# Attention values ahead of the gates for tile 1 and the sample, and cached keys ahead of query weights in the load queue

## The chip, the cores and the metric
The kernel runs on one core of one Trainium2 chip. The metric is the device time of one execution in microseconds. Times inside an execution count from the first instruction of its profile.

## The reference
One inference step of one layer. 256 frames of a new stream (two tiles of 128 rows, `first` and `second`, here tile 0 and tile 1) and the next 16 frames of eight running streams (one tile of 128 rows, `sample`) go through the same weights:
```
proj = rmsnorm(x) @ w_in                 # q, k, v of two branches, an indexer, 2 x 1024 gates
oA   = softmax(top-k keys of branch A) @ vA    # the sample also sees 128 cached keys per stream
oB   = softmax(band of branch B + bias) @ vB   # likewise
x    = x + (sigmoid(gA) * (oA @ w_br_a) + sigmoid(gB) * (oB @ w_br_b)) @ w_out
x    = x + peer(rmsnorm(x))              # 8 heads x 16 experts per row, out of 16384
```
`peer` multiplies a row with `w_pq` (the query weights), scores the result against two sets of 128 keys, takes 16 experts per head, and needs for each of a row's 128 experts one row of `peer_u` (a dot product with the row) and one row of `peer_v` (a weighted sum).

## The kernel before, in words
**Stages.** Tile 0 is projected, attended and merged first. Then VectorE runs 384 dot products with gathered rows of `peer_u` (L1716, 128 rows for each of the three tiles) and 128 weighted sums with rows of `peer_v` for the sample (L1721). GpSimd gathers these rows by indirect DMA (L704) into a ring of six. Everything of tile 1 and of the sample (projection, attention, merge, output, routing) is laid beside these rows. For tiles 0 and 1 the weighted sums are done as a dense product: a matrix of weights is built (`dense_weights`), and in the last stage TensorE multiplies it with all 128 blocks of `peer_v` (L1337), which the load queue streams in.

**What sets the order.** Each engine has its instructions in one written order. The unit is a step of four rows: piece by piece of tile 1 and of the sample has a step number in `SECOND_AT` and `SAMPLE_AT` (L100 to L106), in `QUERY` (L111) and in `ROUTE` (L123), in halves of a step. Every engine walks through the steps and, at each half step, sends the pieces that are due, in the order of a list (L1326 for TensorE, L993 for ScalarE, L1707 for VectorE). A step number fixes only the order on an engine; the time follows from the waits. On VectorE the pieces stand between the rows: after two rows the pieces of that half step follow.

**Pieces that the change touches.** `score_b`, `soft_b` and `values_b` are the scores, the softmax and the product with the values of branch B (`_a` of branch A); `gates` are four products of 8 matmuls (two instructions each) with a quarter of the gate weights, each copied out of one bank by ScalarE through a sigmoid (L779); `branch` are the two products with `w_br_a` and `w_br_b` (L1200), which VectorE multiplies by the gates a step later (L1565 for tile 1, L1568 for the sample). The bank of tile 1's gates (`accumA`) is also that of its values, and likewise `accumB` for the sample, so a gate product waits until the bank has been copied out, and so does the product with the values (L1051 to L1058, L1153 to L1156). ScalarE copies out transposes (L737) and gates, and takes the exponentials of a softmax (L828), after which VectorE normalizes (L1550, L1551). Softmax B of tile 1 overwrites the probabilities of branch A and so waits until TensorE has transposed them (L1533). Before the sample's index scores VectorE clears `qm`, which lies on the transposed rows that tile 1's gates read, and waits for all four of those products (L1474).

**The load queue.** SyncE issues the loads of weights and of the cache in a written order (L524 on). From tile 1 on there are two weight slots, so a quarter of the weights waits until the one before it in its slot has been used: gate 2 for gate 0, gate 3 for gate 1, `br_a` for gate 2, `br_b` for gate 3. A wait of SyncE holds up everything behind it. Cached keys and values come in pairs of heads, `k` 0 to 3 and `v` 0 to 3 of branch A, 4 to 7 of branch B, into two slots each; `k` n waits until the keys n - 2 have been transposed, and `v` 6 and 7 go into slots of the keys 6 and 7. Before `br_a` of the sample SyncE waits for all four of its gate products, since its `x` is loaded over the transposed rows that they read (L585).

Of the kernel before, what the change touches and what calls it, by code (L numbers as in the profile page):

```python
# [73 lines left out]
class Lane:  # L74


    def __init__(self, name, group, t, hT, qT, kT, keys, values, ikT, iqT, oT, merged, merge_tmp, mergedT, gates, h2T,
# [15 lines left out]
                heads_b=61, score_b=[70], soft_b=71, values_b=[87, 87, 87, 87], gates=[62, 71, 80, 98], branch=[91, 105],  # L93
                merge=112, out=[114, 121], scale=130, h2=131, late=78, centroids=48.5, h_late=24)
# [4 lines left out]
LATE_NORM = [p + 1.5 for p in LATE_PROJ]  # L99
SECOND_AT = dict(index_heads=5, index=6, heads_a=7, select=7.5, score_a=[8], soft_a=9.5, values_a=[12.5, 13, 13, 13.5],  # L100
                 heads_b=11.5, score_b=[12], soft_b=13, values_b=[15.5, 16, 16, 16.5],
                 gates=[10, 11, 14, 14.5], branch=[17, 18.5], merge=20, out=[20.5, 22], scale=24, h2=24.5)
SAMPLE_AT = dict(index_heads=5.5, heads_a=12, index=16.5, select=21, score_a=[21.5, 22.5, 23.5, 24], soft_a=26,
                 values_a=[27.5, 28, 28.5, 29.5], heads_b=26.5, score_b=[29.5, 31, 32.5, 34], soft_b=36.5,
                 values_b=[39.5, 40, 40, 40.5], gates=[33, 34.5, 36, 36.5], branch=[42, 43.5], merge=45, out=[46, 47.5],
                 scale=49, h2=50)  # L106
AT = dict(first=FIRST_AT, second=SECOND_AT, sample=SAMPLE_AT)


FIRST = -9  # L110
QUERY = dict(first=[-8, -4, -3, -2], second=[25, 27, 29, 31], sample=[50.5, 53, 54, 56.5])  # L111


def query_at(lane, n, part, lag=0):
# [4 lines left out]
def route_at(first, last=3):  # L119
    return [first + 0.5 * n for n in range(6)] + [first + last]  # L120
# [1 line left out]

ROUTE = [[[-7, -7, -5, -5, -3, -3, 0]] + [route_at(2, 4), route_at(6), route_at(12.5)],  # L123
         [route_at(m) for m in (27.5, 31, 34.5, 42)],
         [route_at(m) for m in (53, 57.5, 75, 80)]]


DENSE = [(35, 44, 1.8), (64.5, 65, 4)]
# [16 lines left out]
def build(nc, i, o):  # L145

    with ExitStack() as ctx:
# [274 lines left out]
        def to(G, name):  # L422
            return S(f"{G.name}_{name}")
# [29 lines left out]
        def _(sp):  # L453
            def weights(owner, name):

                n = load_index(owner, name)
                slot = LOADS[n][2]
                earlier = [k for k in range(n) if LOADS[k][2] == slot]
                if earlier:
                    signalled, value = last_use(earlier[-1])  # L460
                    sp.wait_ge(S(signalled), value)
                sp.dma_start(slot_weights(owner, name), weights_dram(name)).then_inc(S(f"weights_in{slot}"), 16)
# [99 lines left out]
            cache_load("v", 0)  # L562
            cache_load("v", 1)
            cache_load("k", 2)
            weights("second", "pq0")
            cache_load("k", 3)
            weights("second", "pq1")
            cache_load("k", 4)
            cache_load("k", 5)
# [6 lines left out]
            cache_load("k", 6)  # L576
            weights("sample", "gate0")
            cache_load("k", 7)
            for name in ("gate1", "gate2", "gate3"):
                weights("sample", name)  # L580
                if name == "gate1":
                    cache_load("v", 6)
                    cache_load("v", 7)

            sp.wait_ge(to(C, "gate_done"), 4)  # L585
            x_load(SAMPLE)
# [417 lines left out]
        def _(pe):  # L1004
# [39 lines left out]
            def gates(L):  # L1044
                for n, at in enumerate(AT[L.name]["gates"]):
                    yield at
                    if L is A:
                        bank = [sumB, sumB, sumA, sumA][n]
                        pe.wait_ge(*[(to(GF, "group_copied"), 6), (to(A, "gate_copied"), 1), (to(A, "attended"), 1),
                                     (to(A, "gate_copied"), 3)][n])  # L1050
                    elif L is B:  # L1051
                        bank = sumA
                        pe.wait_ge(*[(to(GL, "group_copied"), 13), (to(B, "gate_copied"), 1), (to(B, "attended"), 1),
                                     (to(B, "gate_copied"), 3)][n])
                    else:
                        bank = sumB
                        pe.wait_ge(*[(to(C, "attended"), 1), (to(C, "gate_copied"), 1), (to(C, "gate_copied"), 2),
                                     (to(C, "gate_copied"), 3)][n])  # L1058
                    weights_wait(pe, L.name, f"gate{n}")
                    for c in range(DC):  # L1060
                        ins = pe.matmul(bank, L.hT[:, c, :], slot_weights(L.name, f"gate{n}")[:, c, :],
                                        start=c == 0, stop=c == DC - 1)
                    ins.then_inc(to(L, "gate_done"), 1)
# [83 lines left out]
            def values(L, br):  # L1147
# [3 lines left out]
                if L is A:  # L1151
                    pe.wait_ge(*[(to(GF, "group_copied"), 7), (to(A, "gate_copied"), 2)][br])
                elif L is B:  # L1153
                    pe.wait_ge(to(B, "gate_copied"), [2, 4][br])
                else:
                    pe.wait_ge(*[(to(GL, "group_copied"), 14), (to(C, "gate_copied"), 4)][br])  # L1156
                for hp in range(PAIRS):
                    yield AT[L.name]["values_" + "ab"[br]][hp]

# [197 lines left out]
        def _(v):  # L1357
# [104 lines left out]
            def attention(L):  # L1462
# [49 lines left out]
                for br in range(2):  # L1512
# [32 lines left out]
                                 name + "_logits_read" if k == len(kinds) - 1 else "dve_step")  # L1545
                    step(v.tensor_reduce(rowmax[:, :], pr, AX, ALU.max))
                    step(v.tensor_scalar(rowmax[:, :], rowmax[:, :], -1.0, None, ALU.mult), name + "_rowmax_ready")
                    yield at["soft_" + ab] + (3 if L is A or (L is C and br) else 2)
                    v.wait_ge(to(L, "exp_done"), HEADS * (br + 1))
                    step(v.reciprocal(rowinv[:, :], rowsum[:, :]))  # L1550
                    step(v.tensor_tensor(pr, pr, rowinv[:, :].unsqueeze(2).to_broadcast([P, HEADS, n]), ALU.mult),  # L1551
# [224 lines left out]
```

## Time and profile before

| what | value |
|---|---|
| median of 3 runs | 1351.16 us (1348.49 to 1354.15) |
| the profiled execution | 1357.94 us |
| its span | 1356.1 us |
| mean granted TensorE clock | 0.89 |
| TensorE busy | 1100.9 us (81%) |
| VectorE busy | 967.6 us (71%) |
| GpSimd busy | 670.9 us (49%) |
| moved by DMA | 460.64 MB, mean 340 GB/s |

In the rows, PE is TensorE (PEld its weight loads), DVE is VectorE, ACT is ScalarE, POOL is GpSimd, and SPq is the load queue of SyncE. L12 is line 12 of the kernel. In a row of the timeline the brackets give how long the engine stood idle before it, and what it then waited for. A granted clock of 1 is 2.4 GHz, 0.5 is 1.2 GHz.

### The profile page before, as it was taken

The numbers are of one execution on the slowest core, as the hardware profiler recorded it, in microseconds if no ns is written. First come the engines' busy times: TensorE is split into PE (matmuls) and PEld (weight loads), VectorE is DVE, ScalarE is ACT, GpSimd is POOL, SyncE is SP. The second block draws the span as 40 slices with busy tenths as digits, with TensorE's granted clock in tenths as the row PEclk, the third lists the DMA queues.
The fourth block names the chain that finished last, engine by engine and source line by source line (L and its number), as shares of the span: only waits on it lengthen the run. The fifth ranks groups of instructions, "written<-read, shape, count | busy, mean of one in ns | idle before, by whom it ended". The sixth has DMA issues, their size and how long they took to land. (4 is left out here: it accounts for less than half of the span.)

```text
span 1356.1 us, 13047 instructions
## 1 busy us (share of the span) xinstructions
PE 1100.9 (81%) x4321; PEld 733.4 (54%) x4321; DVE 967.6 (71%) x2135; ACT 308.5 (23%) x844; POOL 670.9 (49%) x570
## 2 busy tenths in 40 slices
PE   6898898996677378667566743779999999999998
PEld 3444583443344377325346732656666666666665
DVE  2631069999778589948888997998865666666666
ACT  2142122222311132121354464970000000000000
POOL 2110036557375455545665566565574454444452
PEclk9889899998798589786678865779999999999999
DMA  9975569969999979989998888779999999999998
GB/s 332 341 297 207 206 232 359 350 217 365 343 357 383 366 275 378 385 326 324 331 367 300 307 282 289 234 224 394 405 409 409 410 409 409 409 409 409 410 406 324
DMA packets 167348, 460.64 MB, mean 340 GB/s; under 512 B 14912, under 2 KB 36848, under 8 KB 167024
## 3 DMA queue, kind: packets, MB, share of 16 engines
q0 software_dynamic: 74784, 271.66, 53.7%
q1 hardware_dynamic: 92496, 188.14, 37.3%
q8 instruction: 34, 0.56, 0.2%
q14 instruction: 34, 0.28, 0.1%
HBM read 453.41 MB, written 6.34 MB: 339 GB/s over the span
## 5 line engine op out<-in xcount | busy, mean ns | idle before, releaser
L704 POOL DMA_INDIRECT rows_ring<-in_peer_u,expert x384 | 498.5, 1298 | 388.7 <-DVE dots L1716 286.5
L1716 DVE CUSTOM_DVE_ANT_0 rows_ring<-rows_ring,arena 128x1024 f32<-128x1024 f32 x384 | 458.6, 1223 | 99.5 <-DMA rows_ring<-in_peer_u,expert 96.5
L1337 PE MATMUL wide<-ring,arena 128*128 128x512 f32 x1024 | 441.6, 594 | 0.7 <-issue 0.7
L1337 PEld LDWEIGHTS wide<-ring,arena 128*128 128x128 f32 x1024 | 302.4, 295 | 139.5 <-issue 3.5
L1721 DVE SCALAR_TENSOR_TENSOR x<-rows_ring,dots,x 128x1024 f32<-128x1024 f32 x128 | 164.4, 1284 | 96.3 <-DMA rows_ring<-in_peer_v,expert 95.8
L704 POOL DMA_INDIRECT rows_ring<-in_peer_v,expert x128 | 128.6, 1005 | 135.2 <-DVE x L1721 123.6
L1015 PE MATMUL transB<-ident,arena 128*128 128x128 f32 x165 | 32.9, 329 | 48.5 <-DMA arena<-in_cache_a_k 18.5
L1015 PEld LDWEIGHTS transB<-ident,arena 128*128 128x128 f32 x165 | 22.1, 165 | 57.3 <-ACT arena L737 20.7
L1322 PE MATMUL accumA<-arena,hot 128*128 128x128 f32 x128 | 23.9, 345 | 34.6 <-issue 23.6
L737 ACT ACTIVATE arena<-transB 128x512 f32<-128x512 f32 (+2 forms) x44 | 24.7, 565 | 115.2 <-PE transB L1015 95.2
L1040 PE MATMUL accumA<-ring,arena 128*128 128x512 f32 (+1 forms) x96 | 41.4, 591 | 4.7 <-DMA ring<-in_w_in 3.5
L619 POOL TENSOR_SCALAR ssx<-ssx 128x1 f32<-128x1 f32 x6 | 2.5, 411 | 80.4 <-ACT rows_ring L725 72.5
L1322 PE MATMUL transA<-arena,hot 128*128 128x128 f32 x128 | 24.4, 351 | 21.5 <-issue 19.8
L1322 PEld LDWEIGHTS accumA<-arena,hot 128*128 128x128 f32 x128 | 21.0, 248 | 38.3 <-issue 38.3
L981 ACT ACTIVATE arena<-arena,turned 128x128 f32<-128x128 bf16 x128 | 41.5, 398 | 0.0
L1287 PE MATMUL wide<-arena 128*128 128x128 f32 x320 | 40.5, 291 | 0.8 <-ACT arena L737 0.8
L1287 PEld LDWEIGHTS wide<-arena 128*128 128x128 f32 x320 | 40.0, 208 | 1.1 <-issue 1.1
L978 ACT ACTIVATE hot<-iota,turned 128x128 f32<-128x128 f32 x128 | 40.5, 390 | 0.0
L1040 PE MATMUL accumA<-arena 128*128 128x512 f32 x80 | 38.2, 634 | 2.7 <-ACT accumA L768 1.9
L1703 DVE TENSOR_SCALAR gain<-iota,turned 128x128 f32<-128x128 f32 x128 | 35.8, 362 | 5.1 <-PE accumA L1322 3.5
L1322 PE MATMUL accumA<-gain,hot 128*128 128x128 f32 x128 | 27.5, 382 | 14.3 <-ACT hot L985 14.3
L1015 PE MATMUL transA<-ident,arena 128*128 128x128 f32 x94 | 18.3, 320 | 24.6 <-DVE arena L1364 8.1
(304 smaller groups left out, 1441.8 us busy)
## 6 DMA issues: line engine op xcount, KB each, us to landing
ring<-in_peer_v SPq DMA_DIRECT2D x128, 512.0 KB, 6.8
arena<-in_w_in SPq DMA_DIRECT2D x15, 2048.0 KB, 15.1
ring<-in_w_in SPq DMA_DIRECT2D x9, 2048.0 KB
arena<-in_w_pq SPq DMA_DIRECT2D x7, 2048.0 KB, 14.1
ring<-in_w_pq SPq DMA_DIRECT2D x5, 2048.0 KB
arena<-in_w_out SPq DMA_DIRECT2D x4, 2048.0 KB, 10.5
arena<-in_w_br_a SPq DMA_DIRECT2D x3, 2048.0 KB, 9.7
ring<-in_w_br_b SPq DMA_DIRECT2D x3, 2048.0 KB
```

The costliest lines, as they stand in the source:

```text
L704: pool.indirect_dma_start(rowbuf[:, n % ROWS, :], None, u_rows if n < U_ROWS else v_rows, index).then_inc(S(f"rows{n % ROWS}"), 16)
L737: ins = act.activation(dst, src, ACT.Copy)
L978: act.activation(hot2[:, n % 2, j * P:j * P + P], iota[:, :], ACT.Abs, bias=turned[:, 1, tok:tok + 1]).then_inc(S("apart"), 1)
L981: ins = act.activation(hot1[0][:, g % 2, j * P:j * P + P], both[:, g % 2, 0, :, j], ACT.Copy, scale=turned[:, 2, tok:tok + 1])
L1015: ins = pe.transpose(L.trans[n % count][:, m * P:m * P + P], src, ident[:, :])
L1040: ins = pe.matmul(accum[u % 2][:, 0:GROUPS[g][2]], L.hT[:, c, :], slot_weights(G.name, name)[:, c, :], start=c == 0, stop=c == DC - 1)
L1287: ins = pe.matmul(L.query_banks[k % 2][:, 0:P], slot_weights(L.name, f"pq{q}")[:, c, k * P:k * P + P], L.h2T[:, c, :], start=c == 0, stop= ...
L1322: ins = pe.matmul(built[(g + 1) % 2][:, j * P:j * P + P], hot2[:, n % 2, j * P:j * P + P], hot1[t][:, n % 2, j * P:j * P + P], start=True, ...
L1337: return pe.matmul(wide[:, 2 * t + half, :], dense[t][:, :, b], vblock[:, b % VBLOCKS, half * 512:half * 512 + 512], start=b == 0, stop=b ...
L1703: ins = v.tensor_scalar(hot1[t][:, n % 2, j * P:j * P + P], iota[:, :], turned[:, 0, tok:tok + 1], turned[:, 2, tok:tok + 1], ALU.is_equal ...
L1716: v.tensor_tensor_reduce(row, row, h2[:, t, :], 1.0, 0.0, ALU.mult, ALU.add, dots[:, t, k:k + 1]).then_inc(S("row_used"), 1)
L1721: v.scalar_tensor_tensor(out=x1[:, SAMPLE, :], in0=row, scalar=dots[:, SAMPLE, k:k + 1], in1=x1[:, SAMPLE, :], op0=ALU.mult, op1=ALU.add). ...
```

## The change
Tile 1: gate product 1 moves from step 11 to 13.5, behind the product with the values of branch A, which now waits for one copied gate, not two. Sample: gates 0 to 3 move from 33, 34.5, 36, 36.5 to 36.5, 40, 41, 42; gates 1 to 3 come after the product with the values of branch B, which waits for one copied gate, not four, and moves from 39.5 to 38. Scores and softmax B of the sample move up by half a step to a step, the second part of that softmax from three steps behind its first to two; branches, merge, output, norm and queries move back by half a step to one. Load queue: keys 3 ahead of the query weights `pq0` of tile 1, and values 6 and 7 ahead of gates 1 to 3 of the sample.
```
-                 gates=[10, 11, 14, 14.5], branch=[17, 18.5], merge=20, ...
+                 gates=[10, 13.5, 14, 14.5], branch=[17, 18.5], merge=20, ...
 SAMPLE_AT = ...
-                 values_a=[27.5, 28, 28.5, 29.5], heads_b=26.5, score_b=[29.5, 31, 32.5, 34], soft_b=36.5,
-                 values_b=[39.5, 40, 40, 40.5], gates=[33, 34.5, 36, 36.5], branch=[42, 43.5], merge=45, out=[46, 47.5],
-                 scale=49, h2=50)
+                 values_a=[27.5, 28, 28.5, 29.5], heads_b=26.5, score_b=[29.5, 31, 32, 33], soft_b=35.5,
+                 values_b=[38, 38.5, 39, 39.5], gates=[36.5, 40, 41, 42], branch=[43, 44.5], merge=46, out=[46.5, 48],
+                 scale=49.5, h2=50.5)
-QUERY = dict(..., sample=[50.5, 53, 54, 56.5])
+QUERY = dict(..., sample=[51, 53, 54, 56.5])
-         [route_at(m) for m in (53, 57.5, 75, 80)]]
+         [route_at(m) for m in (53.5, 57.5, 75, 80)]]
 # the load queue
             cache_load("k", 2)
+            cache_load("k", 3)
             weights("second", "pq0")
-            cache_load("k", 3)
             weights("second", "pq1")
 ...
             cache_load("k", 7)
+            cache_load("v", 6)
+            cache_load("v", 7)
             for name in ("gate1", "gate2", "gate3"):
                 weights("sample", name)
-                if name == "gate1":
-                    cache_load("v", 6)
-                    cache_load("v", 7)
 # TensorE, gates(L): what product n waits for; L is B is tile 1, the last branch is the sample
-  (to(GL, "group_copied"), 13), (to(B, "gate_copied"), 1), (to(B, "attended"), 1), (to(B, "gate_copied"), 3)
+  (to(GL, "group_copied"), 13), (to(B, "attended"), 1), (to(B, "gate_copied"), 2), (to(B, "gate_copied"), 3)
-  (to(C, "attended"), 1), (to(C, "gate_copied"), 1), (to(C, "gate_copied"), 2), (to(C, "gate_copied"), 3)
+  (to(C, "attended"), 1), (to(C, "attended"), 2), (to(C, "gate_copied"), 2), (to(C, "gate_copied"), 3)
 # TensorE, values(L, br)
-                    pe.wait_ge(to(B, "gate_copied"), [2, 4][br])
+                    pe.wait_ge(to(B, "gate_copied"), [1, 4][br])
-                    pe.wait_ge(*[(to(GL, "group_copied"), 14), (to(C, "gate_copied"), 4)][br])
+                    pe.wait_ge(*[(to(GL, "group_copied"), 14), (to(C, "gate_copied"), 1)][br])
 # VectorE, attention(L): when the second part of a softmax is due
-                    yield at["soft_" + ab] + (3 if L is A or (L is C and br) else 2)
+                    yield at["soft_" + ab] + (3 if L is A else 2)
```

## Rows read from the trace of the kernel before

**Rows 1.** The page's first line.
```profile
span 1356.1 us, 13047 instructions
```
**Rows 2.** Busy time by stretch; last three columns granted TensorE clock, DMA share, GB/s.
```profile
core 0: us, PE busy (x) PEld busy (x) DVE busy (x) ACT busy (x) POOL busy (x), PEclk, DMA share, GB/s
500.00:600.00 100.00, 73.25 (x529) 51.57 (x528) 88.11 (x259) 20.26 (x39) 58.17 (x44) 0.87 1.04 379
614.00:631.00 17.00, 13.58 (x161) 11.83 (x161) 12.95 (x24) 2.39 (x4) 12.40 (x9) 0.50 0.92 319
1080.00:1350.00 270.00, 269.55 (x628) 184.65 (x626) 170.28 (x139) 0.23 (x1) 128.04 (x128) 1.00 1.01 402
```
**Rows 3.** VectorE's waits, 190 to 905: us in total, times, longest.
```profile
DVE rows_ring L1716 <- DMA rows_ring<-in_peer_u,expert: 49.0, 51, 5.5
...
DVE arena L1542 <- PE transA L1015: 6.7, 1, 6.7
```
**Rows 4.** Timeline, TensorE: gate product 1 of tile 1 (start, us, what).
```profile
323.73 8.96 PE L1061 MATMUL accumA<-ring,arena 128*128 128x512 f32 x16 [10.64 <-DMA ring<-in_w_in]
```
**Rows 5.** Timeline, ScalarE and VectorE: copy of gate 2 of tile 1, clearing of qm.
```profile
364.94 0.60 ACT L779 ACTIVATE arena<-accumA 128x512 f32<-128x512 f32 x1
...
375.05 1.98 DVE L1475 MEMSET arena<- 128x2304 f32 x1 [0.55 <-DVE arena L1470]
```
**Rows 6.** Timeline, TensorE and VectorE: keys 3, sample's scores A, first query products, their scores.
```profile
461.34 1.11 PE L1015 MATMUL transB<-ident,arena 128*128 128x128 f32 x4 [17.45 <-DMA arena<-in_cache_a_k]
...
469.25 2.29 DVE L1529 SCALAR_TENSOR_TENSOR arena<-wide,arena 128x2048 f32<-128x2048 f32 x1 [9.11 <-PE wide L1140]
...
472.83 3.75 PE L1287 MATMUL accumA<-arena 128*128 128x128 f32 x16 [0.78 <-ACT arena L737]
...
484.71 0.88 DVE L1597 MAX8 rtop<-arena 128x8 f32<-128x128 f32 x4 [3.64 <-ACT arena L893]
```
**Rows 7.** Load queue, 427 to 436: issues in time, then KB and us to landing.
```profile
427.21 6.33 SPq L462 DMA_DIRECT2D arena<-in_w_pq  x1
434.95 1.94 SPq L522 DMA_DIRECT2D arena<-in_cache_a_k  x1
...
arena<-in_w_pq SPq DMA_DIRECT2D x1, 2048.0 KB, 23.0
arena<-in_cache_a_k SPq DMA_DIRECT2D x1, 512.0 KB, 26.3
```
**Rows 8.** Load queue: gate 0 and keys 7 of the sample, the same columns.
```profile
531.37 2.93 SPq L522 DMA_DIRECT2D arena<-in_cache_b_k  x1
...
arena<-in_w_in SPq DMA_DIRECT2D x1, 2048.0 KB, 23.9
arena<-in_cache_b_k SPq DMA_DIRECT2D x1, 512.0 KB, 27.2
```
**Rows 9.** Timeline, VectorE: start and normalizing of the sample's softmax B.
```profile
570.05 2.48 DVE L1542 SCALAR_TENSOR_TENSOR arena<-wide,arena 128x1024 f32<-128x1024 f32 x2
...
612.09 0.20 DVE L1550 RECIPROCAL rowinv<-rowsum 128x8 f32<-128x8 f32 x1 [14.98 <-ACT arena L828]
```
**Rows 10.** TensorE's values B and branch A of the sample; loads of out0 and br_a.
```profile
614.68 1.11 PE L1015 MATMUL transB<-ident,arena 128*128 128x128 f32 x4 [8.60 <-DVE arena L1551]
...
630.89 9.00 PE L1200 MATMUL wide<-arena 128*128 128x512 f32 x16
...
arena<-in_w_out SPq DMA_DIRECT2D x1, 2048.0 KB, 13.1
arena<-in_w_br_a SPq DMA_DIRECT2D x1, 2048.0 KB, 9.7
```
**Rows 11.** Timeline, VectorE and TensorE: gating of branch A, first dense comparisons and product.
```profile
642.32 1.22 DVE L1568 TENSOR_TENSOR arena<-wide,arena 128x1024 f32<-128x1024 f32 x1
653.13 0.69 DVE L1695 TENSOR_TENSOR arena<-arena 128x1024 bf16<-128x1024 bf16 x1
655.93 2.05 PE L1322 MATMUL accumA<-arena,hot 128*128 128x128 f32 x8 [9.18 <-ACT arena L981]
665.91 0.68 DVE L1695 TENSOR_TENSOR arena<-arena 128x1024 bf16<-128x1024 bf16 x1
```

More of the change, by code:

```diff
@@ L101 @@
                  heads_b=11.5, score_b=[12], soft_b=13, values_b=[15.5, 16, 16, 16.5],
-                 gates=[10, 11, 14, 14.5], branch=[17, 18.5], merge=20, out=[20.5, 22], scale=24, h2=24.5)
+                 gates=[10, 13.5, 14, 14.5], branch=[17, 18.5], merge=20, out=[20.5, 22], scale=24, h2=24.5)
 SAMPLE_AT = dict(index_heads=5.5, heads_a=12, index=16.5, select=21, score_a=[21.5, 22.5, 23.5, 24], soft_a=26,
-                 values_a=[27.5, 28, 28.5, 29.5], heads_b=26.5, score_b=[29.5, 31, 32.5, 34], soft_b=36.5,
-                 values_b=[39.5, 40, 40, 40.5], gates=[33, 34.5, 36, 36.5], branch=[42, 43.5], merge=45, out=[46, 47.5],
-                 scale=49, h2=50)
+                 values_a=[27.5, 28, 28.5, 29.5], heads_b=26.5, score_b=[29.5, 31, 32, 33], soft_b=35.5,
+                 values_b=[38, 38.5, 39, 39.5], gates=[36.5, 40, 41, 42], branch=[43, 44.5], merge=46, out=[46.5, 48],
+                 scale=49.5, h2=50.5)
 AT = dict(first=FIRST_AT, second=SECOND_AT, sample=SAMPLE_AT)
 FIRST = -9
-QUERY = dict(first=[-8, -4, -3, -2], second=[25, 27, 29, 31], sample=[50.5, 53, 54, 56.5])
+QUERY = dict(first=[-8, -4, -3, -2], second=[25, 27, 29, 31], sample=[51, 53, 54, 56.5])
 def query_at(lane, n, part, lag=0):
@@ L1052, in gates @@
                         bank = sumA
-                        pe.wait_ge(*[(to(GL, "group_copied"), 13), (to(B, "gate_copied"), 1), (to(B, "attended"), 1),
+                        pe.wait_ge(*[(to(GL, "group_copied"), 13), (to(B, "attended"), 1), (to(B, "gate_copied"), 2),
                                      (to(B, "gate_copied"), 3)][n])
@@ L1056, in gates @@
                         bank = sumB
-                        pe.wait_ge(*[(to(C, "attended"), 1), (to(C, "gate_copied"), 1), (to(C, "gate_copied"), 2),
+                        pe.wait_ge(*[(to(C, "attended"), 1), (to(C, "attended"), 2), (to(C, "gate_copied"), 2),
                                      (to(C, "gate_copied"), 3)][n])
```

## The prediction
> **What bounds the kernel now.** The profiled execution took 1357.94 us, of which its span is 1356.1 [rows 1]; the median of the three runs shown is 1351.16, 6.8 lower. I sum against the profiled execution and carry the difference over to the median. 0.5% of the time, 6.8 us, is about what a measurement of this kernel can tell from no change.
>
> I read the stretches first, then who waited for whom on VectorE, then each of the places that the diff names. In the middle of the run VectorE is busy 88 of 100 us and the DMA engines are full (share 1.04); from 1080 to 1350 us TensorE is busy 269.55 of 270 us and the DMA share is 1.01 [rows 2]. So nothing in the diff makes the last stretch shorter: it can only start earlier or later. When it starts is set by how fast VectorE gets through its 384 rows, and beside rows that were late (49.0 us in 51 small pieces) VectorE lost its time at a few single waits: 6.7 us for tile 1's transposed probabilities, 9.1 us for the sample's scores, 15.0 us for its exponentials [rows 3, 6, 9]. The change is aimed at these three. VectorE takes its rows and its other work in one order, so a wait that is moved to another place costs the same there.
>
> **Tile 1.** Gate product 1 waited 10.64 us for its weights and ran 8.96 us, and the transposes of the probabilities stood behind it on TensorE [rows 4]. With values ahead of gate 1 the transposes need only probabilities that VectorE had finished long before, so the wait of 6.7 us goes. What is late next: ScalarE's copy of gate 1 moves from step 11.5 to 14, behind the exponentials of branch B, whose end at 364.94 is where the copy of gate 2 now begins [rows 5]. VectorE is 6.7 us earlier there, so copy 1 begins at 358.3. Gate product 2 needs that copy and gate product 3 the copy of gate 2 (one bank for all): 358.3 + 0.6 + 9.0 + 0.7 + 9.0 = 377.6. Behind product 3 waits VectorE itself: the clearing of qm (L1475) at 375.05 needs all four products, as qm lies on the transposed tile that they read [rows 5]. So VectorE gives the 6.7 us back and stands **2.5 us later** than before (bounds: 0 if the products run at full clock, 4 if their weights come late). The weights of gate 3, br_a and br_b are asked for later by the same chain; their cover is this wait.
>
> **The last cached keys of branch A.** TensorE waited 17.45 us for the fourth pair's keys, until 461.34, VectorE then until 469.25 [rows 6]. The keys were issued at 434.95 and landed 26.3 us later, behind 2 MB of query weights [rows 7]. Their issue waits for the third pair's buffer, so it stays at 435, plus the 2.5 us of tile 1. Landing without those weights is not in the trace; between 9.7 us (a load of four times the size in an empty queue, [rows 10]) and 26.3 I take 11, what was left to them after the weights had landed at 450.2 (23.0 us after their issue at 427.2). That gives 448.6, and with 7.9 us of scoring (461.34 to 469.25) 456.5, before VectorE asks at about 462.6: the 9.1 us go. If the keys still take 26.3, they stay.
> The query weights now follow the keys, issued at 439.5. For their landing I take the longest of the two loads here, 26.3 us, as they now carry the keys in front and stream beside rows: 465.8 (bounds 13.1, the output weights of [rows 10], and 33). The first query products began at 472.83 and VectorE had their scores at 484.71, after a wait of 3.64 [rows 6]. Everything behind shifts with them: 465.8 against 472.83 is **7.0 us earlier** at step 27.5, with tile 1's loss already in it.
>
> **The sample's second softmax.** Up to step 35.5 the same work follows, 7 us earlier. Softmax B moves a step ahead, and needs the eighth pair scored. Its keys were issued at 531.37 and took 27.2 us behind the 2 MB of gate 0, which took 23.9 [rows 8]; that order stays. So they land at 558.6 - 7 = 551.6, and with 6.5 us of scoring (7.9 as above, half of it at full clock) the softmax starts at 558.1, a little after VectorE gets there. Before, it started at 570.05 and the normalizing stood ready 27.1 us later, at 597.1, and then waited 15.0 us for exponentials that stood on ScalarE behind the copies of gates 1 to 3 [rows 9]. Now only gate 0's copy is near, and it comes behind the exponentials; that wait goes. With two steps in place of three the normalizing ends 27.1 - 7.4 + 2.5 = 22.2 us after the softmax starts: 580.3 in place of 614.6.
>
> **The sample's values, gates and branches.** Before, the four gate products ran while VectorE waited, br_a landed during values B, and branch A started as soon as values ended. Now all of it stands in one row behind the normalizing, because gate 1 waits for values B, gate 3's weights for gate 1's slot, and the load queue waits for gate product 4 before it asks for br_a. From rows: values B 614.68 to 630.89, 16.2; copy 0.7; gate 1 9.0; load of gate 3's weights 13.1 (the output weights, the nearest load alone in the queue; bounds 9.7 and 23.9); gate 3 9.0; br_a 9.7; branch A 9.0 [rows 10]. Together 66.7: VectorE can multiply branch A by its gate at 647.0.
> In the order of the diff it gets there at step 44, some 50 to 56 us after step 37.5 (four and a half steps took from 614.6 to 653.1, and a few of their pieces now lie elsewhere), at 630 to 636. So a **new wait of 11 to 17 us** stands there, in the place of the 15.0. The first dense comparison then ends at 649.0 against 653.8 before [rows 11]: 4.8 us earlier. Branch B is at step 44.5, behind the first dense group on TensorE, whose product began 2.1 us after its comparison and took 2.05 [rows 11]: 649.0 + 2.1 + 2.0 + 9.0 = 662.1. VectorE's multiplication, addition and comparison later (3.2) it is 665.3, where the trace has 666.6: **1.3 us earlier**. Out, norm and query steps of the sample move by half a step to one step with the same work, and what stands behind them is unchanged; I cost them at nothing, as VectorE's rows cover them, and at up to 4 us later if it asks for the output product too soon.
>
> Sum: 1357.94 - 1.3, by the median 1350. This is **no change** that can be measured: 31 us of waits go and about as much comes back.
>
> **Rivals.**
> 1. TensorE runs the row of products at full clock, and the new wait is short. In 614 to 631 the granted clock was 0.50, the 1.2 GHz level, with TensorE busy 13.58 of 17 us [rows 2]. At 2.4 GHz the 16.2 us of values B and the three products of 9.0 us would at most halve, 21.6 us; about half of that, 10 us, can be had, as copies lie between. That gives 1340. For it: the products now follow each other without a gap up to gate 3. Against it: that stretch was as busy in the trace and stayed at 0.50. Chance 0.22.
> The Trainium skill, "TensorE: Matmul & The Clock Gate", Part 1, What's actually happening, says that the gate is throttled by default and that activity releases it; by that rule values and gates in one row would be at full clock and the time 1340. By that rule alone the stretch of [rows 2] should have been released too, and it was not, so the trace bears it out only in part.
> 2. The loads of the row stream beside rows, and the wait at branch A grows: gate 3's weights take 23.9 in place of 13.1 and br_a 13.1 in place of 9.7, because VectorE no longer stands when they are asked for, as it did until 612. That is 14.2 us more, and 1364. It decides from some 21 us for gate 3, 8 more than in the sum. For it: those 23.9 us are of the same matrix in the full stretch. Against it: at that point the queue holds nothing else. Chance 0.22.
> 3. The waits are hidden anyway: the DMA engines are full from 500 to 600 us [rows 2], so rows would have been late where VectorE is early, and the removed waits return as waits for rows, the new ones as full rings. That too gives 1351; it shares the forecast's side. Chance 0.16, with 0.40 for the forecast itself.
>
> **How the numbers follow.** Forecast 1350, its own range 1343 to 1358 (4 us of tile 1 and out, 7 of the loads, either way). Rival 1 gives 1340, with a third of its chance below 1337 (its bound is 1328); rival 2 gives 1364, with half of its chance above 1362. A range from 1337 to 1362 so leaves out 0.07 and 0.11. Faster by over 0.5% (under 1344.4): rival 1, and a tenth of the rest: 0.30. Slower (over 1357.9): rival 2 and a little: 0.23. Within: 0.47.
>
> **What would show it.** Right: VectorE waits at L1475 for gate product 3 of tile 1, some 9 us; no wait at L1529 and L1550; a wait of 8 to 25 us at L1568 for branch A of the sample, with br_a issued within a microsecond after the last gate product. The load of the last keys takes about 11 us, the first query products begin near 466. Wrong: no wait at L1568 (then the gain is 15 us or more), a wait at L1529 that stays, or a wait at L1597 longer than 3.64. If the last stretch takes another time than before from its first product, the reading that it can only be shifted is wrong.

## The result, and the profile after the change

The changed kernel takes **1370.01 us** (median of 12 runs, 1361.0 to 1374.54); the kernel before, on the same chip, 1350.57 us (12 runs, 1344.34 to 1359.33). The ratio is 1.0129, 95% interval 1.0103 to 1.0155: 1.3% slower. The forecast was 1350 with a range up to 1362, so it missed on the time and on the side.

The profiled execution of the changed kernel took 1369.38 us, 0.6 below its median. The one that the prediction was summed against, 1357.94, stands 7.4 above the median of before as 12 runs give it. So the profiles are 11.4 us apart and the medians 19.4. That difference is part of the miss, and comes back below.

Line numbers of the changed kernel, and of experiments made from it, are one less than those of before from the load queue on (L1567 is L1568 of before).

The page's first line:
```profile
span 1367.6 us, 13046 instructions
```
The stretches of the changed kernel, in the columns of [rows 2]. The first is values B of the sample, the next the load of gate 3's weights, then the load of `br_a`, then the last stretch:
```profile
581.00:598.00 17.00, 13.54 (x160) 11.71 (x160) 13.37 (x22) 2.52 (x5) 13.54 (x11) 0.50 0.81 250
...
608.20:628.00 19.80, 7.13 (x16) 2.96 (x16) 19.31 (x75) 1.15 (x2) 11.86 (x10) 0.81 0.98 365
...
638.70:647.20 8.50, 0.00 (x0) 0.00 (x0) 0.00 (x0) 1.99 (x4) 0.00 (x0) 0.64 0.95 352
...
1091.00:1361.00 270.00, 269.93 (x630) 185.31 (x629) 169.75 (x139) 0.23 (x1) 125.53 (x128) 1.00 1.01 403
```
The last stretch is as full of products as in [rows 2] (269.93 of 270 us, before 269.55). It starts later; it doesn't run longer: from the start of its first product to that of its last it takes 441.6 us (920.2 to 1361.8), before 441.1 (907.9 to 1349.0). So the whole loss lies ahead of it, and the place to look is VectorE's waits, from 190 to 930 us, in the columns of [rows 3]:
```profile
DVE rows_ring L1715 <- DMA rows_ring<-in_peer_u,expert: 40.1, 47, 3.1
DVE arena L1567 <- PE wide L1199: 28.9, 2, 26.7
DVE arena L1694 <- ACT arena L980: 11.4, 4, 4.6
DVE x L1577 <- PE wide L1262: 8.7, 2, 6.7
DVE arena L1474 <- PE accumA L1060: 8.1, 1, 8.1
DVE arena L1541 <- issue: 4.9, 1, 4.9
```
The three waits that the change was aimed at (L1542, L1529 and L1550 of before: 6.7, 9.1 and 15.0) are gone. In their place stand one of 8.1 for tile 1's gate products, one of 4.9 ahead of the sample's softmax, and one of **26.7 us for branch A of the sample** (L1567), longer than any of the three. This is VectorE's timeline at those places, with the softmax's normalizing (L1550), the first dense comparison (L1694) and the sum with the output product (L1577):
```profile
375.27 1.98 DVE L1474 MEMSET arena<- 128x2304 f32 x1 [8.14 <-PE accumA L1060]
...
558.06 2.48 DVE L1541 SCALAR_TENSOR_TENSOR arena<-wide,arena 128x1024 f32<-128x1024 f32 x2 [4.90 <-issue]
...
579.19 2.29 DVE L1550 TENSOR_TENSOR arena<-arena,rowinv 128x2048 f32<-128x2048 f32 x1
...
656.47 1.22 DVE L1567 TENSOR_TENSOR arena<-wide,arena 128x1024 f32<-128x1024 f32 x1 [26.67 <-PE wide L1199]
657.72 0.69 DVE L1694 TENSOR_TENSOR arena<-arena 128x1024 bf16<-128x1024 bf16 x1
...
670.25 1.23 DVE L1567 TENSOR_TENSOR arena<-wide,arena 128x1024 f32<-128x1024 f32 x1 [2.19 <-PE wide L1199]
...
691.83 0.69 DVE L1577 TENSOR_TENSOR x<-wide,x 128x512 f32<-128x512 f32 x1 [6.67 <-PE wide L1262]
```
The softmax ends 33 us earlier than in [rows 9], and branch A is used 14.2 us *later* than in [rows 11] (656.47 against 642.32). The output product, which VectorE met with a wait of 6.67 us, is 13.4 us later than in the kernel before, where that wait was 3.76:
```profile
678.43 0.69 DVE L1578 TENSOR_TENSOR x<-wide,x 128x512 f32<-128x512 f32 x1 [3.76 <-PE wide L1263]
```
TensorE's timeline of the changed kernel, from the transposes for values B to the output product, shows how the softmax's lead is lost:
```profile
581.54 1.11 PE L1014 MATMUL transB<-ident,arena 128*128 128x128 f32 x4 [15.63 <-DVE arena L1550]
...
598.52 9.60 PE L1060 MATMUL accumB<-ring,x 128*128 128x512 f32 x16 [0.70 <-ACT arena L841]
608.80 7.13 PE L1060 MATMUL accumB<-arena,x 128*128 128x512 f32 x16 [0.69 <-ACT arena L778]
628.08 10.16 PE L1060 MATMUL accumB<-ring,x 128*128 128x512 f32 x16 [12.14 <-DMA ring<-in_w_in]
647.23 9.14 PE L1199 MATMUL wide<-arena 128*128 128x512 f32 x16 [8.99 <-DMA arena<-in_w_br_a]
...
661.49 8.73 PE L1199 MATMUL wide<-ring,arena 128*128 128x512 f32 x16
...
684.09 7.70 PE L1262 MATMUL wide<-arena 128*128 128x512 f32 x16
```
Behind values B TensorE stands idle twice in the row: 12.14 us for the weights of gate 3, and 8.99 for those of branch A. The load queue says why. Its issues (start, us, engine, line), gate 3's weights and then `br_a`:
```profile
608.15 0.37 SPq L462 DMA_DIRECT2D ring<-in_w_in  x1
...
638.66 0.44 SPq L462 DMA_DIRECT2D arena<-in_w_br_a  x1
```
and the same queue's issues by size and time to landing:
```profile
ring<-in_w_in SPq DMA_DIRECT2D x1, 2048.0 KB, 19.8
arena<-in_w_br_a SPq DMA_DIRECT2D x1, 2048.0 KB, 8.5
```
Gate 3's weights are asked for 0.03 us after gate product 1 has ended (598.52 + 9.60), because only then is their slot free; `br_a` 0.4 us after gate product 3. Each load stands in full in the chain: the first between gate products 1 and 3 (gate product 2 runs beside it), the second between gate product 3 and branch A.

### The profile page after: what moved, and what is told of

Same layout as the page of the kernel before. It is cut to its first block and busy times, and to the rows that moved or that the text cites. A ratio compares the mean times of both kernels' runs of the same rounds, so it can differ in the third digit from the quotient of the medians.

```text
span 1367.6 us, 13046 instructions
## 1 busy us (share of the span) xinstructions
PE 1093.4 (80%) x4321; PEld 728.7 (53%) x4321; DVE 967.5 (71%) x2135; ACT 305.8 (22%) x842; POOL 659.8 (48%) x570
## 5 line engine op out<-in xcount | busy, mean ns | idle before, releaser
L703 POOL DMA_INDIRECT rows_ring<-in_peer_u,expert x384 | 489.9, 1276 | 406.7 <-DVE dots L1715 305.0
L1014 PEld LDWEIGHTS transB<-ident,arena 128*128 128x128 f32 x165 | 21.9, 164 | 56.3 <-DVE arena L1550 19.8
L1321 PE MATMUL accumA<-arena,hot 128*128 128x128 f32 x128 | 23.4, 340 | 33.2 <-issue 27.3
L1060 PE MATMUL accumA<-arena 128*128 128x512 f32 x64 | 29.7, 619 | 16.6 <-ACT arena L778 16.6
L1286 PEld LDWEIGHTS wide<-arena 128*128 128x128 f32 x320 | 40.1, 209 | 1.1 <-issue 1.1
L1039 PE MATMUL accumA<-arena 128*128 128x512 f32 x80 | 38.4, 636 | 2.7 <-ACT accumA L767 1.9
## 6 DMA issues: line engine op xcount, KB each, us to landing
ring<-in_w_pq SPq DMA_DIRECT2D x5, 2048.0 KB, 14.2
```

The source lines that it names most:

```text
L703: pool.indirect_dma_start(rowbuf[:, n % ROWS, :], None, u_rows if n < U_ROWS else v_rows, index).then_inc(S(f"rows{n % ROWS}"), 16)
L1014: ins = pe.transpose(L.trans[n % count][:, m * P:m * P + P], src, ident[:, :])
L1039: ins = pe.matmul(accum[u % 2][:, 0:GROUPS[g][2]], L.hT[:, c, :], slot_weights(G.name, name)[:, c, :], start=c == 0, stop=c == DC - 1)
L1286: ins = pe.matmul(L.query_banks[k % 2][:, 0:P], slot_weights(L.name, f"pq{q}")[:, c, k * P:k * P + P], L.h2T[:, c, :], start=c == 0, stop= ...
L1321: ins = pe.matmul(built[(g + 1) % 2][:, j * P:j * P + P], hot2[:, n % 2, j * P:j * P + P], hot1[t][:, n % 2, j * P:j * P + P], start=True, ...
```

## The experiments

The theory: the loss is made in the sample's chain from values B over gate 1, the load of gate 3's weights, gate 3, the load of `br_a` and branch A. The rivals: A, tile 1's new wait; B, the load queue's new order; C, the later steps of branches, merge and output. The kernels ran in four groups, each beside the kernel before, whose median was 1354.34 for the first four kernels, then 1353.05, 1352.22 and 1353.75; the ratios compare across groups, and expectations in us were made from 1350.6.

### The three parts, each alone

**Tile 1 alone**, on the kernel before:
```
- gates=[10, 11, 14, 14.5]
+ gates=[10, 13.5, 14, 14.5]
...
```
(with the waits of tile 1's gates and values as in the diff).

> The kernel before with tile 1's part alone (gate product 1 behind the values of branch A). Theory (the loss of 19 us is made in the sample's chain from values B over gate 1 and the load of gate 3's weights to branch A, and behind it): tile 1's 6.7 us at its softmax go and come back at the clearing of qm as a wait of 6 to 10 us; 1349 to 1354 us. Rival A (the new wait at the clearing of qm is what costs): 1356 us or more.

1352.72 us, ratio 1.0007 (0.9986 to 1.0028). No change, as the theory had it. VectorE's waits show the exchange, 6.7 us out and this in:
```profile
DVE arena L1475 <- PE accumA L1061: 9.3, 1, 9.3
```
Rival A falls.

**Keys 3 alone**:
```
             cache_load("k", 2)
+            cache_load("k", 3)
             weights("second", "pq0")
-            cache_load("k", 3)
```


> The kernel before with the load queue's part alone: keys 3 ahead of the query weights pq0. Theory: the wait of 9.1 us for the sample's scores goes and nothing takes its place at once, so rows behind step 28 are 8 to 11 us earlier; later steps of the sample are as before and shift with them: 1340 to 1344 us. Rival B (query weights landing later cost what the keys gain, or the lead is lost at the next loads): 1349 to 1353 us.

1355.65 us, ratio 0.9999 (0.9972 to 1.0027). The theory's gain of 7 to 10 us isn't there; the interval leaves 3.8 at most. No change, as rival B had it, but its reason doesn't show: this kernel's own profile has no wait for the sample's scores, and its rows stay some 6 to 9 us ahead of those in the profile of before to the end. That profiled execution took 1349.62 us, 6 below the median of its kernel, as that of before was 7 above. Where the gain went in the median runs is open; the next kernel has something on it.

**The sample alone** (tile 1 and keys 3 as before):
```
- score_b=[29.5, 31, 32.5, 34], soft_b=36.5, values_b=[39.5, 40, 40, 40.5], gates=[33, 34.5, 36, 36.5], ...
+ score_b=[29.5, 31, 32, 33], soft_b=35.5, values_b=[38, 38.5, 39, 39.5], gates=[36.5, 40, 41, 42], ...
```


> The kernel before with the sample's part alone (its steps, waits and values 6 and 7 ahead of gates 1 to 3 in the queue); tile 1 and keys 3 as before. Theory: here the whole loss is made, plus what the other two parts gave back: 1366 to 1378 us, with a wait of 20 us or more for branch A of the sample. Rivals A and B (the loss comes from tile 1 or from the queue): 1350 to 1358 us.

1370.99 us, ratio 1.0117 (1.0084 to 1.0149), with 22.5 us of waiting at one go for branch A. The whole loss is made here. Up to step 31.5 this kernel has the order of the kernel before, keys 3 behind `pq0` among it, so it is also a second trace of that order. The keys, issued at 439.79 us behind the same 2 MB, in the view of the load queue's issues:
```profile
arena<-in_cache_a_k SPq DMA_DIRECT2D x1, 512.0 KB, 15.0
```
TensorE's timeline, at its wait for them:
```profile
454.83 1.12 PE L1014 MATMUL transB<-ident,arena 128*128 128x128 f32 x4 [7.21 <-DMA arena<-in_cache_a_k]
```
They took 15.0 us where [rows 7] has 26.3, TensorE waited 7.21 where [rows 6] has 17.45, and VectorE not at all. In three further kernels with the old order of these loads, VectorE's wait for those scores was 6.3 (tile 1 alone) and, in kernels below, 8.1 and 5.2. So the 9.1 us of [rows 6] are the highest of five executions with that order of loads, which have 0 to 9.1 us there.

### Links taken out of the chain

**`br_a` early**: in the changed kernel `br_a`, whose slot is free once gate product 2 is done, is issued ahead of SyncE's wait for all four.
```
+            weights("sample", "br_a")
             sp.wait_ge(to(C, "gate_done"), 4)
             x_load(SAMPLE)
-            for name in ("br_a", "br_b"):
-                weights("sample", name)
+            weights("sample", "br_b")
```


> The changed kernel with br_a of the sample issued ahead of SyncE's wait for all four gate products (it then waits for gate 2's slot alone). Theory: branch A starts right behind gate product 3, some 9 us earlier than its 647; the wait of 26.7 us for branch A shrinks to about 18 and the time by 5 to 9: 1361 to 1365 us. Rival C (the loss is the later steps of branches, merge and output, not the chain): the 9 us come back there, 1368 to 1372 us.

1359.17 us, ratio to before 1.0037 (1.0016 to 1.0058): 11 us better than the changed kernel (by the ratios 12), a little more than expected, for one load issued 21 us earlier. Against rival C. The longest wait for branch A is now 12.3 us. The load itself took longer than before. Its row among the load queue's issues:
```profile
arena<-in_w_br_a SPq DMA_DIRECT2D x1, 2048.0 KB, 20.7
```
And the stretch of that load in this kernel, in the columns of [rows 2]:
```profile
617.20:637.90 20.70, 8.57 (x16) 3.59 (x16) 15.24 (x53) 1.57 (x4) 8.87 (x7) 0.75 1.02 404
```
The same 2 MB that took 8.5 us take 20.7 here. In the changed kernel VectorE and GpSimd were idle over that load (0.00 us busy in both columns of the third stretch above): no rows were gathered. Here GpSimd starts seven gathers of rows beside it, and gate 3's weights, in the same queue, land in the same time; the DMA engines are full (1.02, 404 GB/s).

**The steps put back**: as the last, and the later steps as in the kernel before.
```
- branch=[43, 44.5], merge=46, out=[46.5, 48], scale=49.5, h2=50.5
+ branch=[42, 43.5], merge=45, out=[46, 47.5], scale=49, h2=50
...
```
(queries and routing of the sample likewise).

> The changed kernel with br_a issued early (1359.2 us) and, beside that, the steps of the sample's branches, merge, output, norm, queries and routing put back to those of the kernel before. Rival C (of the loss, some 9 us lie in these later steps: branch B behind the first dense group, output behind the merge): 1349 to 1353 us. Theory of the chain alone: VectorE only meets the same wait for branch A a step sooner; 1357 to 1362 us.

1358.8 us, ratio to before 1.0051 (1.0021 to 1.008), not to be told from the 1359.17 without this edit. VectorE meets the wait one step sooner and stands longer:
```profile
DVE arena L1567 <- issue: 21.1, 1, 21.1
```
Rival C's 9 us are not there. Whether the later steps cost something smaller isn't settled: the outer ends of the two intervals leave some 5 us.

**Gate 1 ahead of values B**: the changed kernel, with the slot of gate 1 free during the softmax. Values B wait for two copied gates, and gate 2 for values B.
```
- gates=[36.5, 40, 41, 42]
+ gates=[36.5, 37, 41, 42]
```


> The changed kernel with gate product 1 of the sample back ahead of values B (step 37), gates 2 and 3 still behind them. Gate 1's slot is then free at about 579 and gate 3's weights are asked for some 29 us earlier, during the softmax. Theory (the chain through gate 1 and the load behind it is what costs): gates 2 and 3 follow values B without a wait for weights, gate 3 ends near 616, branch A near 634 in place of 656, the wait for branch A falls from 26.7 us to 4 to 8, and the time to 1348 to 1355 us. Rival C (later steps of branches, merge and output cost): 1362 us or more.

1354.54 us, ratio to before 1.0022 (0.9997 to 1.0046): 15.5 us better than the changed kernel (by the ratios 14), by one gate product. Gate 3's weights are asked for at 582.65 in place of 608.15 and nothing waits for them any more; the wait for branch A is 9.6 us, and it is now `br_a` alone, which takes 17.0 us beside rows. That is more than the 4 to 8 expected, and branch A ends at 640.5, not near 634.

Not all of the gain is the load. In the changed kernel TensorE stood idle for 15.63 us ahead of values B, and these took 16.28 us (581.54 to 597.82) at a granted clock of 0.50. Here they come right behind gate product 1 and took 11.70 us (583.35 to 595.05) at 0.84: 4.6 us of the same chain, which no run separates from the load. They are no part of the loss, as values B took 16.28 us at 0.50 in the kernel before, too. TensorE at the start of values B, gate product 3 and branch A:
```profile
583.35 0.63 PE L1014 MATMUL transB<-ident,arena 128*128 128x128 f32 x4 [0.73 <-issue]
...
606.48 7.13 PE L1060 MATMUL accumB<-ring,x 128*128 128x512 f32 x16 [0.69 <-ACT arena L778]
631.11 9.43 PE L1199 MATMUL wide<-arena 128*128 128x512 f32 x16 [17.50 <-DMA arena<-in_w_br_a]
```

**Both links**: gate 1 ahead, and `br_a` early.

> As the kernel with gate product 1 ahead of values B, and br_a also issued ahead of SyncE's wait for the four products. Theory: br_a is then asked for near 606 and branch A ends at 629 to 635; no wait for branch A of more than 4 us; 1345 to 1352 us. If the time is as without the second edit (within 2 us), branch A had stopped being the bound.

1351.31 us, ratio 0.9989 (0.9955 to 1.0023). No wait for branch A is left at VectorE but 2.2 us (for branch B), and with the two links out the kernel is back at the time of before. Whether the second link still matters once the first is out, the two intervals don't tell (3.2 us apart).

### A way to have the exponentials without the chain

The 15.0 us of [rows 9] stood there because the exponentials came behind ScalarE's copies of gates. It is enough to move two gates behind the exponentials *on ScalarE* and leave all four ahead of values B. On the kernel before:
```
- gates=[33, 34.5, 36, 36.5]
+ gates=[33, 34.5, 37.5, 38]
```


> The kernel before with gate products 2 and 3 of the sample two steps later (37.5 and 38 in place of 36 and 36.5), so that ScalarE's copies of them come behind the exponentials of softmax B; values B still wait for all four copies. Theory: VectorE's wait of 15 to 17 us for the exponentials goes; values B start when gate 3 has been copied, near 607 in place of 615; branch A ends near 632 and VectorE waits some 5 us for it; 1341 to 1346 us. Rival (the 15 us cover late rows and weights): 1350 to 1355 us.

1345.68 us, ratio 0.997 (0.9946 to 0.9994). Faster, if by little. ScalarE's timeline: the copy of gate 1, the first exponential, the copies of gates 2 and 3.
```profile
575.54 0.60 ACT L779 ACTIVATE arena<-accumB 128x512 f32<-128x512 f32 x1 [16.90 <-PE accumB L1061]
...
578.02 0.49 ACT L828 ACTIVATE arena<-arena,rowmax 128x256 f32<-128x256 f32 x1
...
584.23 0.60 ACT L779 ACTIVATE arena<-accumB 128x512 f32<-128x512 f32 x1 [0.88 <-PE accumB L1061]
592.29 0.60 ACT L779 ACTIVATE arena<-accumB 128x512 f32<-128x512 f32 x1 [7.46 <-PE accumB L1061]
```
The exponentials no longer wait for the copy of gate 3, and VectorE does not wait for them. Values B start at 592.98, earlier than the expected 607, right behind gate product 3, and VectorE does not wait for branch A either, where some 5 us were expected. Some of it comes back at once as late rows: 13.0 us of such waits from 589 to 616, where the kernel before has 4.0 from 612 to 639. The longest:
```profile
599.81 1.23 DVE L1716 CUSTOM_DVE_ANT_0 rows_ring<-rows_ring,arena 128x1024 f32<-128x1024 f32 x1 [4.30 <-DMA rows_ring<-in_peer_u,expert]
```

**With keys 3 ahead** of the query weights:

> The kernel before with gate products 2 and 3 two steps later and, beside that, keys 3 ahead of the query weights. Theory: the wait of 8.1 us for the sample's scores that the first edit's profile still shows goes too, but the rows are late in its place where the queue is full, as keys 3 alone gave nothing: within 3 us of the first edit alone, 1340 to 1346 us. Rival (the two waits are independent and both are won): 1336 to 1339 us.

1343.72 us, ratio 0.9937 (0.9904 to 0.997), within 2 us of the edit alone; as the theory had it, though the intervals overlap.

**With gate 1 at 36 too** (in place of keys 3):

> The kernel before with gate products 1, 2 and 3 of the sample at 36, 37.5 and 38, so that the exponentials of tile 1's routing (due at 36 on ScalarE) no longer stand behind the copy of gate 1. Theory (ScalarE's copies wait for weights, and what stands behind them makes VectorE wait): the 5.8 us that VectorE waited for those exponentials go; 1340 to 1345 us. Rival (VectorE then waits for late rows instead): no different from gates 2 and 3 alone, 1344 to 1348 us.

1345.39 us, ratio 0.9943 (0.9906 to 0.9979). The wait of 5.8 us for the routing's exponentials, which the kernel with the copies behind still had, is gone from the profile; in its place VectorE waits 5.9 us for branch A. The median lies in the rival's range and 0.4 us above the theory's; by the ratio (0.9943 of 1350.6 is 1342.9) the time is within the theory's. The two are not told apart.

**Combined**: gates at 33, 36, 37.5, 38, keys 3 ahead, `br_a` early.

> The kernel before with keys 3 ahead of the query weights, gate products 1 to 3 of the sample at 36, 37.5 and 38, and br_a issued ahead of SyncE's wait for the four products. Theory: each of the three waits before the sample's branches is gone, but branch A waits for values B, and these for the copy of gate 3, so VectorE still waits some 6 us for branch A, and the time is that of the parts: 1340 to 1345 us. Rival (the parts add up): 1335 to 1339 us.

1343.05 us, ratio **0.9925** (0.9898 to 0.9952): 0.75% faster than before, and within the theory's range. It has the lowest median of all kernels here, but its interval and that of the kernel with keys 3 (0.9937) overlap. The parts don't add up: branch A waits for values B, these for gate 3, and VectorE still stands:
```profile
DVE arena L1568 <- issue: 5.9, 1, 5.9
```
**Gate 3 behind branch A**, on the combined kernel; values B wait for three copied gates, and gate 3 for values B:
```
- gates=[33, 36, 37.5, 38]
+ gates=[33, 36, 37.5, 42.5]
```


> As the combined kernel, but gate product 3 behind branch A (step 42.5), and values B wait for three copied gates, not four. Gate 3 feeds branch B alone, so the chain to branch A is values B, copy, branch A: values B some 10 us earlier, branch A near 613 in place of 623, no wait for it. Theory (the sample's chain to branch A sets VectorE's place at step 43): 5 us faster than the combined kernel, 1335 to 1341 us. Rival (branch B, now behind gate 3 and the load of br_b in gate 3's slot, is what VectorE waits for a step later): as the combined kernel or slower, 1341 to 1350 us.

1349.07 us, ratio 0.9977 (0.9947 to 1.0008), 6 us worse than the combined kernel. The rival was right: the wait moves on to branch B, whose weights wait for gate 3's slot.
```profile
DVE arena L1568 <- PE wide L1200: 10.9, 1, 10.9
```
It is the change's own mistake again, on a smaller scale.

### One row for all kernels

From the timelines of the profiled executions: when VectorE begins to normalize the softmax of the sample, when it multiplies branch A by its gate, and when it adds the first output product; the last column is the execution's time less that of the output. Each row is one execution; the medians stand above.

| kernel | normalized | branch A | output | time | time - output |
|---|---|---|---|---|---|
| before | 612.3 | 642.3 | 678.4 | 1357.9 | 679.5 |
| changed | 579.2 | 656.5 | 691.8 | 1369.4 | 677.6 |
| `br_a` early | 581.2 | 645.2 | 681.9 | 1361.2 | 679.3 |
| and steps put back | 577.7 | 640.4 | 676.2 | 1355.9 | 679.7 |
| gate 1 ahead | 578.7 | 640.6 | 678.4 | 1357.8 | 679.4 |
| both links | 580.3 | 637.0 | 673.8 | 1350.6 | 676.8 |
| copies behind | 589.3 | 629.7 | 665.9 | 1345.4 | 679.4 |
| and keys 3 ahead | 585.7 | 623.4 | 660.4 | 1342.5 | 682.0 |
| and gate 1 at 36 | 592.3 | 629.5 | 666.7 | 1348.7 | 682.0 |
| combined | 587.0 | 624.8 | 662.0 | 1341.2 | 679.2 |
| gate 3 behind branch A | 586.8 | 618.8 | 666.4 | 1344.9 | 678.5 |

The time is the place of the sample's output plus 677 to 682 us, in every kernel (677.1 to 677.4 in the three parts alone). The output stands 35 to 38 us behind branch A (48 where branch B is late). When the softmax is done says nothing about the end: the changed kernel has it 33 us earlier than before and ends 11 later.

## Why the prediction was wrong, point by point

**Right.** That the last stretch can only be shifted. The last stretch takes 441.6 us where it took 441.1. Tile 1's exchange: VectorE waits 8.1 us at the clearing of `qm`, foretold some 9, and tile 1 alone changes nothing. The waits at L1529 and L1550 go. The softmax starts at 558.06, foretold 558.1, and is normalized at 581.5 (579.19 + 2.29), foretold 580.3. VectorE stands ahead of branch A from 629.8, foretold 630 to 636. A new wait for branch A takes the place of the 15.0 (26.67 us, just above the 8 to 25 named as a sign), and `br_a` is issued within a microsecond after the last gate product. The chain had been named link by link. Two signs ahead of it missed on the good side, without changing where the softmax starts: keys 3 landed after 5.2 us, not about 11, and the first query products began at 458.86, not near 466.

**The step that failed: "Together 66.7: VectorE can multiply branch A by its gate at 647.0".** It came at 656.5. Of the 9.5 us, 1.2 are the later start, and **6.7 are one term, the load of gate 3's weights: 13.1 put down, 19.8 measured**. Gate products 1 and 3 took 9.6 and 10.2 in place of 9.0 (1.8); `br_a` gave 1.2 back, and the rest are gaps between the links. The 13.1 were those of a load "alone in the queue". Alone in its queue the load of gate 3's weights was, too; but GpSimd gathered rows through the same 16 DMA engines all the while (10 gathers, share 0.98, in the second stretch of the profile after). In these 19.8 us the load queue moved 2.10 MB and the gathers 5.13; in the 13.1 us of the load that the price came from, 2.53 and 2.08 (and that load was not alone in its queue: the second output weights were issued 6.86 us behind it). No run changed the gathers alone, but the bytes account for the difference, at 365 GB/s in the one and 353 in the other. This was rival 2, whose 1364 us came nearest to the time; its 23.9 was nearer for this load than the value taken, its 13.1 for `br_a` too long: there VectorE stood, so no rows were asked for. Against this rival I had held that "at that point the queue holds nothing else". The question should have been what the engines hold.

The Trainium skill, "DMA: Bandwidth & Descriptors", Queues, rings and completion order, says that each DMA engine takes turns between the queues it has work for; by that rule a load beside gathers gets a part of the engine whatever stands in its own queue, and the 8.5 us without gathers against 19.8, 17.0 and 20.7 beside them agree (the last had part of gate 3's weights ahead of it in its own queue too).

**The second step that failed: "1.3 us earlier", and out, norm and queries "at nothing".** I followed the chain to the third dense comparison, half a step on, and let the gain of placing branch A behind more rows count as time won. It is only work done earlier. That comparison came at 672.77, 6.9 us later than in [rows 11], and the output product another 6.5 us later still: VectorE waits 2.19 us for branch B, 0.65 at a comparison and 6.67 for the output product (L1577), where it waited 3.76 before, and I had put this at nothing, at most 4. The table has the simple reading: the output follows branch A after some 36 us in either order (36.1 before, 35.4 after), whatever VectorE does in between. With branch A at 647.0, 4.7 us later than in [rows 11], the output is as much later, and so is the end: even with my own terms the forecast ought to have been some 5 us slower than the profiled execution, not 1.3 faster. With 656.5 it is 14 later; the output came 13.4 later and the execution ended 11.4 later.

**The third: "by the median 1350".** I summed against one execution, 1357.94, and carried its 6.8 us above the median over to the changed kernel. The changed kernel's profiled execution stands 0.6 below its median instead. Why the one of before was slow is not shown: it had 9.1 us of waiting for keys 3, but the kernel with the copies behind has 8.1 there and its profiled execution, 1345.36, stands at its median, 1345.68. Shown is that executions with the same order of loads lost 0 to 9.1 us there, and that keys 3 alone gave no gain that can be measured. So the 9.1 could not be counted whole as a gain of the median. 12.7 us (1369.38 against the 1356.64 that I summed to) are the two steps above, and 7.3 this one: together the 20 us from 1350 to 1370.

**Rival 1**, products at full clock, fell in its first part: values B took as long as in [rows 10], 16.28 us at a granted clock of 0.50, which is the 1.2 GHz level, with TensorE busy 13.54 of 17 us. Gate product 2, right behind another product, ran its 7.13; those that came behind values B or a stand took 9.1 to 10.2. By the rule of the Trainium skill, "TensorE: Matmul & The Clock Gate", Part 1, What's actually happening, that activity releases the clock, values B should have been faster; the trace of the changed kernel does not agree, but in it TensorE had stood idle 15.63 us right ahead of them. In the experiments that let values B follow a gate product the rival's mechanism is there: with both links out they took 10.46 us (585.14 to 595.60) at a granted clock of 1.00. TensorE's timeline there, their first transposes and their last product:
```profile
585.14 0.64 PE L1014 MATMUL transB<-ident,arena 128*128 128x128 f32 x4 [0.73 <-issue]
...
594.54 1.06 PE L1183 MATMUL accumB<-arena 128*64 128x16 f32 x32
```
In the changed kernel only gate product 0 lies ahead of values B, and it had ended at 565.90. **Rival 3**, full DMA engines hiding the waits, holds for a part in the kernel with the copies behind, where late rows took up some of what was won (13.0 us against 4.0 in the 27 us behind the normalizing); in the changed kernel rows were late 40.1 us in all, less than the 49.0 before.

## What to carry to other kernels

Before an operation is moved behind another, follow its buffer: whose load waits for that slot, who waits for that load, and is the time of this load now covered or laid bare. Here one gate product of some 10 us, moved behind values B, laid bare two loads of 2 MB, 19.8 and 8.5 us. Where only the copies were reordered and the slots still came free early, the aim was reached at no such price. Then look for the one place whose time the end follows (here the sample's output, 677 to 682 us ahead of it in every kernel), and price every edit there, not at the wait it removes. And a wait read from one execution should be read in a second one before it is counted as a gain.

## What the runs showed of the hardware

A 2 MB load from the load queue took 8.5 us in the changed kernel with no gathers in flight, and 14.2 to 20.7 us in the loads followed above that ran beside GpSimd's gathers of rows, at a nearly full DMA share in either case (0.95 in the first, 1.02 in the longest). In the 8.5 us the load queue moved all of the 2.99 MB (a part of the next load among them); in the 19.8 us of gate 3's weights it moved 2.10 of 7.23 MB, the gathers the rest, at 352 and 365 GB/s in all. This fits that a wait of VectorE itself speeds up the load that it waits for, as rows stop being fetched, and that a shorter wait makes the loads near it slower: `br_a` took 8.5 us under a wait of 26.7, and 20.7 where the wait was 12.3 (with part of gate 3's weights ahead of it). No run changed the gathers alone.

Values B, the same products in every kernel, took 16.3 us at a granted clock of 0.50 in all seven kernels in which TensorE had stood idle 8.60 to 18.36 us right ahead of them, and 10.5 to 14.0 us at 0.65 to 1.00 in the seven in which they followed a gate product after 0.73 to 1.60 us.

The loads of cached keys, 512 KB, landed after 26.3, 23.4 and 15.0 us in the kernel before, with tile 1 alone and with the sample alone, which have the same order of loads there; they were issued at different times behind the same 2 MB, and landed at 461.3, 461.2 and 454.8.
